# Mirrored tokens in the Fourier branch, column strips, and half of the values projected inside the attention

## The chip, the cores and the metric

One Trainium2 chip, eight cores, one kernel. Each core computes 2048 of the 4096 tokens of one of four sequences; two cores share a sequence and exchange nothing. The metric is the device time in microseconds (us) of the slowest core. It was 1118.21 us before the change (median of three runs, 1116.96 to 1119.69).

## The reference

```
h = RMSNorm(x);  z = h @ w_in             # NA q/k/v | Fourier u | memory q | 3 gates
y_na  = NeighbourhoodAttn2D(q, k, v) @ w_na_o     # 8 heads x 64, window of 8 rows x 16 columns, bias
y_f   = Re(FFT2_{position, group channel}(u)) @ w_f    # 4 groups x 128 channels, 4096 positions
y_mem = CrossAttn(q, RMSNorm(mem)) @ w_mem_o      # 4 heads x 128, 256 memory tokens
x = x + (sig(g_na)*y_na + sig(g_f)*y_f + sig(g_mem)*y_mem) @ w_out
x = x + relu(RMSNorm(x) @ w_ff1)^2 @ w_ff2
```

The 4096 tokens are a grid of 64 rows and 64 columns. A core owns 32 rows. Its attention needs the queries of these and the keys and values of these and four rows more (18 tiles of 128 keys). The Fourier transform needs u of all 4096 tokens, and only its real part is wanted.

## The kernel before, in words

The order of the work is written out by hand in one program for each engine, with semaphores between them; no planner moves anything. All PSUM use is by eight named banks.

**First stage** (the list `ITEMS`). Tokens come in 17 blocks of 256 (one of them memory), are squared (L933), summed by TensorE (L563), and scaled by VectorE (`token_scale`, L1156) into `HT`, which holds all normalised tokens. TensorE takes one item after the other: values (`v`, 18 items of eight 512-column products, L615), keys and queries (`k`, `q`, L620), keys and values of the memory (`mk`, `mv`). Keys and queries are normalised over ScalarE and VectorE. The memory items stand 24 items ahead of the end of the list.

**Attention** (the loops over `s`, one for each engine). There are 64 steps: four pairs of heads by 16 tiles of queries. In step s TensorE issues, in this order: the scores of tile s (`scores`, L679, three to five 256-column products), half a slot of filling work (`slot_in`, L654, four 512-column products), the outputs of tile s-2 (`outputs`, L692), in every second step the row transform of a slot (`slot_out`, L665), and the turn of tile s-3 (`turn_outputs`, L699), which needs VectorE's divided outputs. ScalarE takes the exponentials (L1038). VectorE does in its step s: in even steps the copy of a slot's bank to SBUF (L1253), then reciprocal (L1259) and division (L1263) of tile s-3, then the product of tile s's exponentials with the bias (L1277).

The filling is the Fourier branch: 32 slots, one for every pair of columns of tokens, each eight products of 512 columns with the tokens `HT[:, k, i:4096:32]` as weights, then one product with the row table. `slot_in` fills slot (s+2)//2 in step s, half in each of two steps; the copy of slot s//2 is in step s. The transformed rows go through a DRAM scratch (64 stores, two loads) while the memory attention runs.

**Columns** (`column_dft`, L774): 20 groups of eight products of 64 columns turn the gathered rows into the real result `Z`; `column_copies` (L1146) writes each group to SBUF in three pieces.

Behind it stand the gates (L842, L853, L856), the output projection (L883) and the feed-forward (L906, L918), which the change leaves alone.

## Time and profile before

| | us |
|---|---|
| median of three runs | 1118.21 |
| span of the profiled execution, slowest core | 1115.1 |
| median less that span (the execution's own time is not listed apart) | 3.1 |
| first stage, to the last value item | 0 to 153.3 |
| attention, first score to the end of step 63 | 156.1 to 282.1 |
| column transform | 345.4 to 356.7 |
| gates, projection, feed-forward | 357 to the end |

The profile is of one execution on the slowest core. Busy time is the union of an engine's instructions; a matmul's duration is its latency, while the next one starts much earlier, so its pace is read from a row that merges several. PE is TensorE's matmul, PEld its weight loads, DVE VectorE, ACT ScalarE. What stands behind "<-" in brackets ended the idle time before the instruction.

### The profile page before, as it was taken

To read this page: it belongs to the slowest core of one execution; us is meant where nothing else is said; L and a number is where in the kernel's file an instruction comes from. 1 tells how busy PE (TensorE), PEld (TensorE's weight loads), DVE (VectorE), ACT (ScalarE), POOL (GpSimd) and SP (SyncE) were. 2 spreads that over 40 slices of the span, in tenths; PEclk is the share of its full clock that TensorE was granted. 3 is DMA by queue.
4 is the path that set the end of the run, shared out by engine and by line. 5 is a ranking of instruction groups with operands and counts; after the bars stand their busy time and mean duration, and the time that the engine had idled before them with its cause. 6 is when DMAs were issued, how large, how long until landed. Compare 5 with 4: busy or idle time off the path is not lost.

```text
span 1115.1 us, 18239 instructions; the slowest of 8 cores (1113.1 to 1115.1 us)
## 1 busy us (share of the span) xinstructions
PE 1065.1 (96%) x5588; PEld 521.9 (47%) x5698; DVE 570.0 (51%) x1004; ACT 539.8 (48%) x979; POOL 91.8 (8%) x236
## 2 busy tenths in 40 slices
PE   3899999999988999999999999999999999999998
PEld 2445456666435444444444444444444444444443
DVE  3577866677667444444444462707070707070707
ACT  3688989998796222222222446060606070606060
POOL 0000154440320000000000000000000000000000
PEclk9999999999999999999999999999999999999999
DMA  9675635471693822122201810040404040404008
GB/s 267 212 206 189 189 68 89 87 124 47 114 207 92 141 38 38 38 38 38 38 1 31 232 41 1 1 76 1 76 1 77 0 77 1 76 1 76 1 1 302
DMA packets 28859, 92.92 MB, mean 83 GB/s; under 512 B 2656, under 2 KB 15072, under 8 KB 21984
## 3 DMA queue, kind: packets, MB, share of 16 engines
q0 software_dynamic: 7648, 40.90, 21.6%
q1 hardware_dynamic: 21120, 50.86, 14.6%
q8 instruction: 50, 0.82, 0.3%
q14 instruction: 41, 0.34, 0.1%
HBM read 117.96 MB, written 12.58 MB: 117 GB/s over the span
## 4 chain that ended last, share of the span: by engine, by line
PE 82%; ACT 8%; issue 5%; DVE 3%; DMA 1%; SPq 0%; ACTq 0%; DVEq 0%
PE ps L906 20%; PE ps L918 20%; PE ps L842 15%; PE ps L856 5%; PE ps L883 5%; PE ps L654 3%; PE ps L853 2%; PE ps L620 2%; ACT arena L1038 2%; PE ps L615 2%; PE ps L679 1%; DMA arena<-xT 1%; PE ps L710 1%; ACT arena L1069 1%; PE ps L774 1%
## 5 line engine op out<-in xcount | busy, mean ns | idle before, releaser
L1362 DVE TENSOR_TENSOR arena<-ps,arena 128x512 f32<-128x512 f32 x256 | 176.7, 691 | 255.5 <-PE ps L918 222.8
L906 PE MATMUL ps<-arena 128*128 128x512 bf16 x1004 | 221.6, 379 | 1.1
L918 PE MATMUL ps<-arena 128*128 128x512 bf16 x1003 | 221.2, 379 | 1.1
L1135 ACT ACTIVATE arena<-ps 128x512 f32<-128x512 f32 x128 | 76.3, 596 | 242.8 <-PE ps L906 242.4
L842 PE MATMUL ps<-arena 128*128 128x512 bf16 x752 | 179.9, 379 | 0.8
L918 PEld LDWEIGHTS ps<-arena 128*128 128x128 bf16 x1024 | 100.2, 98 | 120.8
L906 PEld LDWEIGHTS ps<-arena 128*128 128x128 bf16 x1024 | 100.1, 98 | 120.9
L1101 ACT ACTIVATE arena<-ps,vec 128x512 f32<-128x512 f32 x96 | 66.0, 687 | 181.3 <-PE ps L842 181.3
L1327 DVE TENSOR_TENSOR arena<-arena,ps 128x512 f32<-128x512 f32 x96 | 66.1, 688 | 132.1 <-PE ps L856 95.2
L842 PEld LDWEIGHTS ps<-arena 128*128 128x128 bf16 x768 | 75.1, 98 | 90.4
L1137 ACT ACTIVATE arena<-arena 128x512 bf16<-128x512 f32 x128 | 80.5, 629 | 12.1 <-ACT arena L1135 0.4
L1038 ACT ACTIVATE arena<-ps 128x512 bf16<-128x512 f32 (+1 forms) x136 | 72.5, 615 | 1.4 <-PE ps L679 1.2
L654 PE MATMUL ps<-arena 128*128 128x512 bf16 x238 | 62.3, 382 | 6.7 <-ACT arena L1049 2.6
L856 PE MATMUL ps<-arena 128*128 128x512 bf16 x251 | 65.1, 379 | 1.9 <-issue 1.7
L1277 DVE TENSOR_TENSOR arena<-arena 128x1024 bf16<-128x1024 bf16 (+2 forms) x64 | 45.7, 715 | 34.3 <-ACT arena L1038 17.2
L883 PE MATMUL ps<-arena 128*128 128x512 bf16 x251 | 59.7, 379 | 0.2
L1156 DVE SCALAR_TENSOR_TENSOR arena<-arena,vec 128x256 bf16<-128x256 f32 x136 | 55.4, 480 | 8.3 <-ACT arena L942 8.2
L620 PE MATMUL ps<-arena 128*128 128x512 bf16 x250 | 59.0, 379 | 0.5
L1333 DVE TENSOR_TENSOR arena<-arena 128x512 f32<-128x512 f32 x64 | 44.3, 692 | 6.7
L654 PEld LDWEIGHTS ps<-arena 128*128 128x128 bf16 x256 | 33.0, 146 | 21.4 <-issue 11.4
L526 POOL DMA_DIRECT2D arena<-w_ff x7 | 3.7, 529 | 449.0 <-PE ps L918 362.6
L856 PEld LDWEIGHTS ps<-arena 128*128 128x128 bf16 x256 | 25.0, 98 | 32.0 <-issue 2.0
(123 smaller groups left out, 1059.9 us busy)
## 6 DMA issues: line engine op xcount, KB each, us to landing
arena<-xT SPq DMA_DIRECT2D x22, 1024.0 KB, 9.2
arena<-w_ff POOLq DMA_DIRECT2D x16, 1024.0 KB, 13.7
arena<-w_gate POOLq DMA_DIRECT2D x8, 1024.0 KB, 8.9
y<-arena SPq DMA_DIRECT2D x15, 512.0 KB, 3.1
arena<-w_qkv SPq DMA_DIRECT2D x6, 1024.0 KB, 15.1
arena<-nabias_e POOLq DMA_DIRECT2D x4, 1024.0 KB, 10.9
xscratch<-arena SPq DMA_DIRECT2D x64, 64.0 KB, 2.3
arena<-xscratch SPq DMA_DIRECT2D x2, 2048.0 KB, 31.1
```

Of the source, the lines that this page charges most:

```text
L620: ins = e.matmul(out, lhsT=w, rhs=h_rows(k, 8 * a, 8), start=(k == 0), stop=(k == 7))
L654: ins = e.matmul(out, lhsT=HT[:, k, i:4096:32], rhs=wu[:, k, :], start=(k == 0), stop=(k == 7))
L842: ins = e.matmul(pg[:], lhsT=gws[s][:, br, k, :], rhs=h_rows(k, 8 * tb, 8), start=(k == 0), stop=(k == 7))
L856: ins = e.matmul(py[:], lhsT=wos[s][:, br // 2, k, :], rhs=att[:, k, tsl], start=(k == 0), stop=(k == 3))
L883: ins = e.matmul(out_bank(w)[:], lhsT=wout[:, k, d * 128:(d + 1) * 128], rhs=mT[:, k, tb * 512:(tb + 1) * 512], start=(k == 0), stop=(k == 7))
L906: ins = e.matmul(ff_bank(g)[:], lhsT=w1s[s][:, k, fc * 128:(fc + 1) * 128], rhs=h2T[:, k, tb * 512:(tb + 1) * 512], start=(k == 0), stop=( ...
L918: ins = e.matmul(ff_bank(g)[:], lhsT=w2s[s][:, fc, d * 128:(d + 1) * 128], rhs=aTs[s][:, fc, tb * 512:(tb + 1) * 512], start=(fc == 0), st ...
L1038: e.activation(out=PTr[par][:, bi * 512:bi * 512 + ncol], in_=ps[SCORE_BANKS[use % 4]][:, 0:ncol], func=AF.Exp).then_inc(a_e, 1)
L1135: e.activation(out=t, in_=ff_bank(48 * grp + i)[:], func=AF.Relu).then_inc(a_rl, 1)
L1137: e.activation(out=aTs[s][:, fc, tb * 512:(tb + 1) * 512], in_=t, func=AF.Square).then_inc(a_at, 1)
L1327: e.tensor_tensor(out=sg, in0=sg, in1=gate_banks(idx)[1][:], op=ALU.mult).then_inc(v_m, 1)
L1362: e.tensor_tensor(out=x1[tb][:, d, :], in0=ff_bank(g)[:], in1=x1[tb][:, d, :], op=ALU.add).then_inc(v_f2, 1)
```

## The change

- Tokens are stored by strips of 16 columns. A core's own 2048 tokens and the mirrored 2048 of the other rows (row 63-r, column 64-c) stand 2048 apart in `HT`. When a block of the other half is scaled, VectorE adds the own tokens to it (`v_he`).
- The Fourier branch then projects 17 groups where it had 32 slots. For 15 of them TensorE first makes 260 columns from the sums (kind "a"); VectorE replaces the sums by differences (`difference`, stride 16); two or more steps later TensorE makes the other 252 columns from the differences (kind "b"). Columns 0 and 32 are done whole, first as sums ("h"), then as differences ("o").
- The row transform combines two groups in three products (17 transforms). The column transform has 20 groups of four products of 128 columns, and three extra ones, with `column_copies` in one or two pieces. The scratch has 32 stores.
- Value items hold two token tiles and four heads: 10 items in the first stage. The values of heads 4 to 7 for tiles 0 to 15 are projected in the attention (kind "v", eight 256-column products a step).
- The table `FILL` says which piece TensorE does in step s, in the place of `slot_in`. VectorE's work on the piece stands in the same step s of its own loop, ahead of the reciprocal and the division.

```diff
-SLOTS = [("f", i) for i in range(30)] + [("q", 0), ("f", 30), ("q", 1), ("f", 31)]
+FILL = {s: ("v", f) for f, s in enumerate([0, 1, 2, 3] + list(range(5, 28, 2)))}
+for _p in range(3):
+    for _n, _at in ((0, 4), (1, 8)):
+        FILL[8 * _p + _at], FILL[8 * _p + _at + 2] = ("a", 2 * _p + _n), ("b", 2 * _p + _n)
+FILL[28], FILL[30] = ("a", 6), ("b", 6)
+for _p in range(4):
+    for _n, _at in ((0, 32), (1, 35)):
+        FILL[6 * _p + _at], FILL[6 * _p + _at + 2] = ("a", 7 + 2 * _p + _n), ("b", 7 + 2 * _p + _n)
+FILL.update({56: ("h", 0), 57: ("h", 1), 58: ("q", 0), 59: ("q", 1), 60: ("o", 0), 61: ("o", 1), 62: ("q", 2), 63: ("q", 3)})
+ROWS_AT = {10: 0, 11: 1, 18: 2, 19: 3, 26: 4, 27: 5, 30: 6, 37: 7, 38: 8, 43: 9, 44: 10, 49: 11, 50: 12, 55: 13, 56: 14, 62: 15, 63: 16}
...
             for s in range(68):
                 if s < 64:
                     scores(s)
-                if s < 66:
-                    slot_in((s + 2) // 2, s % 2)
+                if s in FILL:
+                    fill(s)
                 if 2 <= s < 66:
                     outputs(s - 2)
...
-                if s % 2 == 0 and s // 2 < 34 and SLOTS[s // 2][0] == "f":
-                    slot_out(s // 2)
                 if 3 <= s < 67:
                     turn_outputs(s - 3)
+                if s in ROWS_AT:
+                    row_dft(ROWS_AT[s])
...
+                elif kind in ("a", "b"):
+                    out = ps[BANK_OF["u", i]][:, 0:260] if kind == "a" else ps[BANK_OF["u", i]][:, 260:512]
+                    if kind == "a":
+                        wait_bank("u", i)
+                        e.wait_ge(v_he, 8)
+                        e.wait_ge(v_wu, 8)
                     else:
+                        e.wait_ge(v_ho, i + 1)
+                    for k in range(8):
+                        ins = e.matmul(out, lhsT=HT[:, k, 2048 + COLS[i]:4096:16], rhs=wu[:, k, 0:260] if kind == "a" else wu[:, k, 260:512], start=(k == 0), stop=(k == 7))
+                    ins.then_inc(p_a if kind == "a" else p_u, 1)
...
+            def difference(x):
+
+                other = HT[:, :, 2048 + x:4096:16]
+                e.scalar_tensor_tensor(out=other, in0=HT[:, :, x:2048:16], scalar=2.0, in1=other, op0=ALU.mult, op1=ALU.subtract).then_inc(v_ho, 1)
+
+            def copy_u(i):
+                e.wait_ge(p_u, i + 1)
+                if i >= 4:
+                    e.wait_ge(p_x, 1 + max(n for n, of in enumerate(ROWS_OF) if i - 4 in of))
+                e.tensor_copy(out=Ur[i % 4], in_=ps[BANK_OF["u", i]][:]).then_inc(v_u, 1)
+
             for s in range(67):
...
+                kind, i = FILL.get(s, ("", 0))
+                if kind == "v" and i % 2 == 1:
+                    t = i // 2
+                    e.wait_ge(p_v, t + 1)
+                    src = ps[BANK_OF["v", t]][:].rearrange("p (f h d) -> p f h d", f=2, h=4)
+                    e.tensor_copy(out=Va[:, 2 * t:2 * t + 2, 4:8, 0:64], in_=src).then_inc(v_v, 1)
+                elif kind == "a":
+                    e.wait_ge(p_a, i + 1)
+                    difference(COLS[i])
+                elif kind == "b":
+                    copy_u(i)
+                elif kind == "h" and i == 1:
+                    copy_u(15)
+                    difference(0)
+                elif kind == "o" and i == 1:
+                    copy_u(16)
...
+                if n >= HALO_BLK:
+
+                    i = 7 if n == HALO_BLK else n - 10
+                    e.wait_ge(v_h, 8 * n + 8)
+                    other = hm.rearrange("p k (c t) -> p k c t", c=4) if n == HALO_BLK else strips(1, i)
+                    e.tensor_tensor(out=strips(1, i), in0=strips(0, i), in1=other, op=ALU.add).then_inc(v_he, 1)
...
-                pos = z_bank(q)[:].rearrange("p (w j) -> p w j", j=16)
-                for jj in range(8):
+                pos = z_bank(q)[:].rearrange("p (w j t) -> p w j t", j=8, t=2)
+                for jj in range(4):
```

TensorE's order in the attention. Before, step 4; a step runs from a row of `scores` (L679) to a turn (L699):

```order
L679 MATMUL ps<-arena 128x256 [waits a_e]
L679 MATMUL ps<-arena 128x256
L679 MATMUL ps<-arena 128x256 [waits a_e]
L679 MATMUL ps<-arena 128x256
L654 MATMUL ps<-arena 128x512 [waits a_x]
L654 MATMUL ps<-arena 128x512 x3
L692 MATMUL ps<-arena 128x65 [waits v_pm,a_ot]
L692 MATMUL ps<-arena 128x65 x9
L665 MATMUL ps<-arena,cst 128x512 [waits v_u]
L699 MATMUL ps<-cst,onb 128x128 [waits v_on]
```

Now step 4, the first with a piece of kind "a" (L732 is `scores`, L689 the piece, L747 `outputs`, L754 the turn):

```order
L732 MATMUL ps<-arena 128x256 [waits a_e]
L732 MATMUL ps<-arena 128x256
L732 MATMUL ps<-arena 128x256 [waits a_e]
L732 MATMUL ps<-arena 128x256
L689 MATMUL ps<-arena 128x260 [waits v_v,v_he,v_wu]
L689 MATMUL ps<-arena 128x260 x7
L747 MATMUL ps<-arena 128x65 [waits v_pm,a_ot]
L747 MATMUL ps<-arena 128x65 x9
L754 MATMUL ps<-cst,onb 128x128 [waits v_on]
```

The half-slot has become a piece of eight products; the row transform (L665) has left the place ahead of the turn.

VectorE's order in the attention. Before, steps 6 and 7 (L1253 is the copy of a slot, L1259 and L1263 are reciprocal and division, L1277 the product with the bias):

```order
L1253 CAST arena<-ps 128x512 [waits p_u,p_x]
L1259 RECIPROCAL rc<-ps 128x2 [waits p_o]
L1263 TENSOR_TENSOR onb<-ps,rc 128x128 [waits p_ot,v_r]
L1277 TENSOR_TENSOR arena<-arena 128x1024 [waits a_nabi,a_e,p_o]
L1259 RECIPROCAL rc<-ps 128x2 [waits p_o]
L1263 TENSOR_TENSOR onb<-ps,rc 128x128 [waits p_ot,v_r]
L1277 TENSOR_TENSOR arena<-arena 128x1024 [waits a_nabi,a_e,p_o]
```

Now steps 6, 7 and 8 (L1320 is `copy_u`, L1328 the copy of values, L1314 the difference, L1346 and L1350 reciprocal and division, L1364 the product with the bias):

```order
L1320 CAST arena<-ps 128x512 [waits p_u]
L1346 RECIPROCAL rc<-ps 128x2 [waits p_o]
L1350 TENSOR_TENSOR onb<-ps,rc 128x128 [waits p_ot,v_r]
L1364 TENSOR_TENSOR arena<-arena 128x1024 [waits a_nabi,a_e,p_o]
L1328 CAST arena<-ps 128x2x4x64 [waits p_v]
L1346 RECIPROCAL rc<-ps 128x2 [waits p_o]
L1350 TENSOR_TENSOR onb<-ps,rc 128x128 [waits p_ot,v_r]
L1364 TENSOR_TENSOR arena<-arena 128x1024 [waits a_nabi,a_e,p_o]
L1314 SCALAR_TENSOR_TENSOR arena<-arena 128x8x128 [waits p_a]
L1346 RECIPROCAL rc<-ps 128x2 [waits p_o]
L1350 TENSOR_TENSOR onb<-ps,rc 128x128 [waits p_ot,v_r]
```

Each of the three steps has an instruction ahead of the reciprocal that waits for TensorE's piece of the same step (`p_u`, `p_v`, `p_a`).

## Rows read from the trace of the kernel before

**Rows 1.** The page: span of the profiled execution, busy time by engine.
```profile
span 1115.1 us, 18239 instructions; the slowest of 8 cores (1113.1 to 1115.1 us)
...
PE 1065.1 (96%) x5588; PEld 521.9 (47%) x5698; DVE 570.0 (51%) x1004; ACT 539.8 (48%) x979; POOL 91.8 (8%) x236
```

**Rows 2.** Busy time of each engine in five stretches (its columns in the first line).
```profile
core 6: us, PE busy (x) PEld busy (x) DVE busy (x) ACT busy (x) POOL busy (x), PEclk, DMA share, GB/s
27.00:96.50 69.50, 64.84 (x330) 32.81 (x338) 48.54 (x97) 53.08 (x78) 1.04 (x1) 0.98 0.70 203
96.50:153.30 56.80, 53.40 (x279) 27.27 (x283) 44.09 (x89) 48.66 (x78) 16.60 (x49) 1.00 0.57 163
156.10:282.10 126.00, 117.53 (x1080) 79.72 (x1101) 85.45 (x217) 117.20 (x291) 41.89 (x140) 1.00 0.47 85
282.10:288.90 6.80, 6.31 (x48) 3.48 (x46) 5.08 (x12) 1.14 (x6) 3.22 (x4) 1.00 0.10 23
345.40:356.70 11.30, 10.58 (x165) 9.33 (x165) 9.16 (x29) 7.17 (x24) 0.00 (x0) 1.00 0.34 83
```

**Rows 3.** Single lines, first and last start: key and query products, scores.
```profile
L620 PE MATMUL ps<-arena x250: 376/379/379, 32.5 to 143.6; 128*128 128x512 bf16 x125
L679 PE MATMUL ps<-arena x256: 269/272/273, 156.1 to 280.8; 128*128 128x256 bf16 x128
```

**Rows 4.** Timeline, 252.5 to 256: start us, us, engine, line, operation.
```profile
252.55 0.22 PE L699 MATMUL ps<-cst,onb 128*128 128x128 bf16 x1
...
252.60 0.49 PE L679 MATMUL ps<-arena 128*128 128x256 bf16 x3
...
252.88 0.56 DVE L1277 TENSOR_TENSOR arena<-arena 128x768 bf16<-128x768 bf16 x1 [0.66 <-ACT arena L1038]
252.93 1.03 PE L654 MATMUL ps<-arena 128*128 128x512 bf16 x4
253.35 0.16 DVE L1259 RECIPROCAL rc<-ps 128x2 f32<-128x2 f32 x1
...
253.62 0.29 DVE L1263 TENSOR_TENSOR onb<-ps,rc 128x128 bf16<-128x128 f32 x1
...
253.96 0.40 PE L692 MATMUL ps<-arena 128*128 128x65 bf16 x8
...
254.19 0.22 PE L699 MATMUL ps<-cst,onb 128*128 128x128 bf16 x1
...
254.25 0.71 PE L679 MATMUL ps<-arena 128*128 128x256 bf16 x5
...
255.21 1.06 PE L654 MATMUL ps<-arena 128*128 128x512 bf16 x4 [0.26 <-ACT arena L1049]
255.23 0.68 DVE L1253 CAST arena<-ps 128x512 bf16<-128x512 f32 x1
255.83 0.16 DVE L1259 RECIPROCAL rc<-ps 128x2 f32<-128x2 f32 x1
```

**Rows 5.** Groups by line and shape: count, busy us, mean ns, idle before and its releaser.
```profile
L1038 ACT ACTIVATE arena<-ps 128x512 bf16<-128x512 f32 x120 | 68.1, 636 | 1.4 <-PE ps L679 1.2
L1156 DVE SCALAR_TENSOR_TENSOR arena<-arena,vec 128x256 bf16<-128x256 f32 x136 | 55.4, 480 | 8.3 <-ACT arena L942 8.2
L1277 DVE TENSOR_TENSOR arena<-arena 128x1024 bf16<-128x1024 bf16 x48 | 34.7, 722 | 22.0 <-PE ps L692 17.1 <-ACT arena L1038 4.9
L654 PEld LDWEIGHTS ps<-arena 128*128 128x128 bf16 x256 | 33.0, 146 | 21.4 <-issue 11.4
L1339 DVE SCALAR_TENSOR_TENSOR arena<-arena,vec 128x512 bf16<-128x512 f32 x32 | 22.3, 745 | 5.5 <-ACT arena L1111 5.2
L1253 DVE CAST arena<-ps 128x512 bf16<-128x512 f32 x32 | 21.8, 682 | 0.3 <-PE ps L654 0.3
L679 PEld LDWEIGHTS ps<-arena 128*128 128x128 bf16 x256 | 21.5, 97 | 5.1 <-issue 1.6
L699 PE MATMUL ps<-cst,onb 128*128 128x128 bf16 x64 | 13.9, 217 | 1.0 <-DVE onb L1263 0.6
L1277 DVE TENSOR_TENSOR arena<-arena 128x768 bf16<-128x768 bf16 x8 | 4.5, 558 | 6.9 <-ACT arena L1038 6.9
```

More of the change, by code:

```diff
@@ L117, in h_block @@
+BANK_OF = {(kind, i): bank for kind, i, bank in FILL_BANKS}
+BEFORE = {}
+for _n, (_kind, _i, _bank) in enumerate(FILL_BANKS):
+    _was = [(k, i) for k, i, b in FILL_BANKS[:_n] if b == _bank]
+    BEFORE[_kind, _i] = _was[-1] if _was else None
 def h_block(n):
@@ L208, in build @@
         psb = [p[:].bitcast(BF16) for p in ps]
-        ident, blk64, ones, row_dft = cst[:, 0, :], cst[:, 1, :], cst[:, 2, :], cst[:, 3, :]
+        ident, blk64, ones, row_own, row_other, row_minus = (cst[:, n, :] for n in range(6))
         HT = reg(HT_OFF, 32768).rearrange("p (k t) -> p k t", k=8)
@@ L410, in sync_prog @@
             e.dma_start(out=cwf, in_=cwf_d).then_inc(d_cwf, 16)
[L411 removed]
+            for s in range(2):
                 e.wait_ge(d_xo[s], 32 * 8)
[L413 to L415 removed]
+            e.wait_ge(p_u, 17)
+            for par in range(2):
+                for a in range(2):
+                    o = 64 * par + 32 * a
+                    e.dma_start(out=upper[o:o + 32, 0:4, :], in_=xsc_d[:, a, par].rearrange("c (k j) e -> c k (j e)", k=4)).then_inc(d_xt, 16)
             def load_x(tb):
@@ L468, in copy_queries @@
+                for s in range(4):
+                    for n, (c, x) in enumerate(half_strips(4 + s)):
+                        part = QT[pr, hp, 512 * c + 64:512 * c + 448].rearrange("p (b r x) -> p b r x", b=3, r=8)[:, :, :, x:x + 8]
+                        ins = e.tensor_copy(out=dst[:, 4 + s:16:4, 64 * n:64 * n + 64].rearrange("p b (r x) -> p b r x", r=8), in_=part)
                 ins.then_inc(g_qc, 1)
@@ L660, in slot_out, with wait_bank @@
-            def slot_out(t):
-                kind, i = SLOTS[t]
-                out = ps[5 + t % 2][:]
-                if kind == "f":
-                    e.wait_ge(v_u, i + 1)
-                    e.matmul(out, lhsT=row_dft, rhs=Ur[i % 2], start=True, stop=True).then_inc(p_x, 1)
-                else:
-                    e.wait_ge(m_sq, i + 1)
-                    e.matmul(out, lhsT=ones, rhs=msq[i % 2], start=True, stop=True).then_inc(m_s, 1)
+            def wait_bank(kind, i):
+                was = BEFORE[kind, i]
+                if was is not None:
+                    e.wait_ge({"v": v_v, "u": v_u, "x": a_x, "q": m_ln}[was[0]], was[1] + 1)
@@ L1478, in _consts @@
 def _consts(hf):
-    c = np.zeros((128, 4, 128))
+    c = np.zeros((128, 6, 128))
     c[:, 0] = np.eye(128)
@@ L1483, in _consts @@
     c[:, 2] = 1.0
-    c[:, 3] = _row_dft(hf)
-    return _bf16(c)
+    own, other, first = _row_tables(hf)
+    c[:, 3], c[:, 4], c[:, 5] = own, other, -other
+    return _bf16(c), _bf16(first)
 def _vecs(norm1_g, norm2_g, mem_norm_g, b_gate, na_q_g, na_k_g, mem_q_g, mem_k_g):
@@ L1532, in make_in_maps @@
         edges, others = _na_tables(na_rpb, hf)
-        halves.append({"nabias_e": edges, "nabias_i": others, "ftab": _column_dft(hf), "consts": _consts(hf)})
+        consts, first = _consts(hf)
+        halves.append({"nabias_e": edges, "nabias_i": others, "ftab": _column_dft(hf), "consts": consts, "rowtab0": first})
     maps = []
```

508 lines of the change are left out of this document (278 added, 230 removed).

## The prediction

> **What bounds the kernel now.** I read the page first: the profiled execution spans 1115.1 us, and TensorE is busy for 1065.1 us of it [rows 1]. The median of the runs is 1118.2 us, 3.1 us above this span, and I carry that distance over unchanged. So time can only be won where TensorE works less or waits less, and it is lost wherever TensorE waits more. The busy time by stages comes next [rows 2]. The reader should see that in the first stage (27 to 153 us) and in the attention (156 to 282 us) no engine has much room. In the attention TensorE is busy for 117.5 us and ScalarE for 117.2 of 126.0 us, VectorE for 85.5. The gates and the feed-forward behind 357 us are not touched.
>
> The first and last score product mark the attention's 64 steps [rows 3]; a step takes 126.0 / 64 = 1.97 us. How a step runs is in the timeline [rows 4]. From one turn (L699) to the next, the step without a Fourier copy takes 254.19 - 252.55 = 1.64 us, all of it TensorE's issue. Paces follow from merged rows (length less one latency, over count less one): a 256-column product 0.109 us (five take 0.71, one takes 0.272), a 512-column one 0.217 (four take 1.03), a 65-column one 0.030 (eight take 0.40). So such a step is 4 x 0.109 + 4 x 0.217 + 8 x 0.030 + 0.05 = 1.6 us. VectorE ends its division (L1263) at 253.91, ahead of the turn at 254.19 that needs it. In the next step VectorE copies the Fourier bank (L1253 at 255.23) while TensorE has just begun the following half-slot (255.21). **What it copies was finished a step earlier, so it hardly waits**: 0.3 us in all for 32 copies [rows 5].
>
> **The change, part by part.**
>
> *First stage.* Eight value items of eight 512-column products leave it, 64 x 0.217 = 13.9 us of TensorE; all lay ahead of the memory items, which end at 96.5 us (24 items follow them before and after). The first key products start at 32.5 us [rows 3], behind five megabytes of tokens and weights where now four suffice. But ScalarE is busy for 53.1 us of 27 to 96.5 us and keeps that work. The best share that any engine reaches in the two windows is TensorE's 53.4 / 56.8 = 0.94. So the stretch can shrink to about 53.1 / 0.94 = 56.5 us: -13.0 us. Behind the memory items VectorE gets eight additions of 2048 bf16 elements. The nearest rows are the bias products, 558 ns for 768 elements and 722 for 1024 [rows 5], so 0.64 ns per element and 1.38 us for 2048: 11.0 us on 44.1. Then 55.1 / 0.94 = 58.6 us where 56.8 stood: +2.0. The bounds: no gain if the transfers, not TensorE, set the start (then about -1), and -17 if engines overlap perfectly. I take **-11.0 us**.
>
> *Between the stages.* Slot 0 is gone from 153.3 to 156.1 us, and nothing stands between the last value item and the first scores: result latency 0.27, VectorE's copy 0.68 and a hop of 0.06 remain. 2.8 - 1.1 = **-1.7 us**.
>
> *Attention, work.* Inside the 64 steps, 240 Fourier products of 512 columns (30 of the 32 slots; the first and the last lie outside) become 15 pairs of 260- and 252-column groups and two full ones, worth 136: 104 fewer, -22.6 us of TensorE. Entering are 128 value products of 256 columns, +14.0. ScalarE loses 15 copies (636 ns is its 512-column row, 9.5 us) and four bias pieces. VectorE loses 15 Fourier copies, gets eight value copies, and gets 16 differences. If only work counted, this stage would shrink.
>
> *Attention, order.* It does not run by work alone. In every step TensorE issues scores, then one piece of filling (eight 256-column products), then the outputs of two steps ago, then the turn of step s-3, which waits for VectorE's division. VectorE's queue has, in the same step s, the work on **that same piece of filling** ahead of the division. The difference or copy cannot begin until TensorE has finished the filling of this very step, and TensorE cannot turn until it and the division are over. Before, the copy was of a bank filled a step earlier. It is a round trip of PE, DVE and PE inside one step:
>
> - Filling done: 0.05 + 4 x 0.109 + 7 x 0.109 + 0.272 = 1.53 us after the step's start; VectorE starts at 1.59 (hop 0.06).
> - Copy: its successor starts 0.60 us after it (255.23 to 255.83). Reciprocal to end of division: 0.56 us (253.35 to 253.91) [rows 4]. Hop and turn: 0.08. A copy step takes 1.59 + 0.60 + 0.56 + 0.08 = **2.83 us**.
> - Difference: 1024 elements at a stride of 32 bytes in two operands, a form that the trace does not show. The nearest rows of its operation are 480 ns for 256 and 745 for 512 elements [rows 5]: 1.035 ns per element, so 1.28 us (1.20 to the next start). Its lower bound is the 0.72 us of the contiguous 1024-element product; the upper is double the slope, 2.33. I take 1.28, as it is the same operation. A difference step takes **3.43 us**.
>
> Counting the filling table: 15 difference steps (51.5 us); 15 copy steps (42.5); seven value-copy steps from step 3 on (19.8); step 57 with a copy and a difference (4.0); step 61 (2.8). Of the other 25, 15 carry filling without a same-step copy, or come before step 3, at 1.65 (24.8), and ten carry none at some 1.3 (13.0). The 17 row transforms stand behind the turn: 16 x 1024 columns and 384, 16 x 0.44 + 0.16 = 7.2 us. Sum **165.6 us against 126.0: +39.6**. The tail behind step 63 loses the last slot's eight products, 8 x 0.217: **-1.7**.
>
> TensorE's weights of the Fourier slots are read at a stride, and such a load took 146 ns where a close one took 97 [rows 5]. Both hide behind a 0.109 us product as long as loads overlap; if they did not, 30 groups x 8 x 0.04 = +9 us. I cost it at nothing.
>
> *Columns.* 160 products of 64 columns took 11.3 us with VectorE's copies close behind (9.2 busy) [rows 2]. Now there are 83 of 128 columns, and copies in one or two pieces where there were three. At the same pace per product (0.07) they take 5.8 us; at the same pace per column, 11.3. I take 7.3: **-4.0 us**. The scratch transfers halve and were hidden.
>
> Sum: -11.0 - 1.7 + 39.6 - 1.7 - 4.0 = +21.2. On the span, 1136.3; on the median, **1139.4 us**.
>
> **The Trainium skill on the difference.** The stride of the differences crosses 32 bytes at every element. By the Trainium skill, SBUF — State Buffer, "Door 1: The DMA port swizzle", SBUF is read in lines of 16 bytes and each access that crosses to a new line pays a penalty, so bf16 may stride over eight elements at most for free. By that rule the differences come out dearer than 1.28 us; the slower load of strided weights points the same way.
>
> **Rivals.**
>
> *Dear differences (slower still).* If each element costs double, a difference takes 2.33 us. All 16 stand in the round trip: +16 x 1.06 = 17 us, 1156.4 us. For it: 146 against 97 ns. Against: those are loads of another engine, which hide.
>
> *The round trip hides, work decides (faster).* If VectorE's turn on the filling came before TensorE needs the division, each stage would run at its busiest engine's share. TensorE's 117.5 - 22.6 + 14.0 = 108.9 us at its share of now, 0.93, is 117.1 us, -8.9. The sum would be -11.0 - 1.7 - 8.9 - 1.7 - 4.0 = -27.3: 1091 us. It decides once TensorE has over 1.2 us (0.60 + 0.56 + hop) to do between the end of the filling and the turn. In the timeline it has the outputs alone, 0.24 us, less the latency. Against it is the order of both queues; for it, that I may have misread a start that the trace of before cannot show.
>
> *The start gives nothing (slower).* If token transfers or ScalarE bind the first stage, its -13 shrinks to about -2: 1150 us. For it: ScalarE's share would be near 1.
>
> *Shorter stalls (about no change).* If a difference cost 0.72 us (-9), first stage and columns took their best values (-6 and -2.5), and five more steps overlapped (-5), 1117 us is left.
>
> **How the numbers follow.** Forecast 0.58; dear differences 0.14; start gives nothing 0.08; work decides 0.14; shorter stalls 0.06, split evenly between the three signs. A measurement of this kernel tells about 0.2% (2.2 us) from none. Slower by over 0.2%: 0.58 + 0.14 + 0.08 + 0.02 = 0.82. Same: 0.02. Faster: 0.14 + 0.02 = 0.16. The range leaves out the work-decides case and the outer edges of the others: from 1118, where the shortest stalls end, to 1160, a little above the dear differences. The likeliest case alone runs from 1122 (cheap differences, best start) to 1150.
>
> **What would show it.** Right: the stretch from first to last score near 163 us; steps of 3.4 and 2.8 us where the filling is a difference or a copy; the turn waiting for the division for 40 us or more in all, where it waited 0.6; ScalarE's share in the attention near 0.65. Memory items end near 83 us, first scores near 143. The difference's row gives its price: 1.28 or 2.3. Wrong: if the turn hardly waits and the step of a difference takes under 2 us, the round trip is not there and the kernel is faster. TensorE's granted clock was 1.00 throughout the attention, at its level of 2.4 GHz; a lower one there would be a loss that I have not counted.

## The result and the profile after

After the change the kernel takes 1269.41 us (median of four runs, 1269.36 to 1269.64) where the kernel before takes 1118.47 (four runs, 1116.96 to 1119.69): a ratio of 1.135, 95% interval [1.134, 1.137]. It is slower, as forecast, but by 151 us and not by 21, and far outside the range. The page after the change (span, busy time by engine, and the granted clock of TensorE in 40 slices, in tenths):

```profile
span 1267.8 us, 18276 instructions; the slowest of 8 cores (1263.4 to 1267.8 us)
...
PE 1094.6 (86%) x5767; PEld 557.3 (44%) x5767; DVE 645.8 (51%) x995; ACT 531.0 (42%) x923; POOL 82.5 (7%) x173
...
PEclk8899977887666899999999999999999999999999
```

The same five stretches as in [rows 2] (core, length, busy time of each engine, clock, DMA share):

```profile
27.00:98.20 71.20, 58.02 (x294) 29.80 (x293) 38.05 (x73) 46.71 (x74) 1.58 (x2) 0.87 0.62 163
98.20:158.70 60.50, 54.25 (x341) 32.59 (x339) 56.70 (x104) 52.25 (x82) 12.21 (x33) 1.00 0.58 176
165.10:438.40 273.30, 154.19 (x1254) 116.19 (x1255) 156.96 (x227) 112.81 (x250) 36.15 (x91) 0.75 0.15 27
438.40:444.70 6.30, 5.50 (x49) 2.88 (x48) 4.50 (x11) 1.58 (x5) 2.84 (x4) 1.00 0.43 117
499.80:510.90 11.10, 10.36 (x90) 8.84 (x89) 8.91 (x18) 6.70 (x14) 0.00 (x0) 1.00 0.34 114
```

| us | before | after | change | forecast |
|---|---|---|---|---|
| start of the first score | 156.1 | 165.1 | +9.0 | -12.7 |
| first score to end of step 63 | 126.0 | 273.3 | +147.3 | +39.6 |
| from there to the column transform | 63.3 | 61.4 | -1.9 | -1.7 |
| column transform | 11.3 | 11.1 | -0.2 | -4.0 |
| behind it, to the end of the span | 758.4 | 756.9 | -1.5 | 0 |

Together that is 152.7 us on the span; the distance from span to median is 1.8 us less than before, which leaves the 151 us. The attention holds nearly all of them, and no engine is full there: TensorE is busy for 154 of 273 us, VectorE for 157. What it waits for is in the groups by line (columns as in [rows 5]), and below them in three of TensorE's waits (in all, times, longest):

```profile
L1314 DVE SCALAR_TENSOR_TENSOR arena<-arena 128x1024 bf16<-128x1024 bf16 x16 | 75.4, 4716 | 33.2 <-PE ps L689 33.2
L754 PE MATMUL ps<-cst,onb 128*128 128x128 bf16 x64 | 16.1, 252 | 110.0 <-DVE onb L1350 110.0
L641 PE MATMUL ps<-arena 128*128 128x512 bf16 x256 | 65.9, 407 | 11.2 <-DVE arena L1276 9.8 <-DVE arena L1252 1.4
L1223 DVE TENSOR_TENSOR arena<-arena 128x2048 bf16<-128x2048 bf16 x8 | 9.8, 1225 | 0.8
```

```profile
PE ps L689 <- ACT arena L1105: 6.6, 4, 2.0
PE ps L698 <- ACT arena L1105: 1.6, 1, 1.6
PE ps L732 <- DVE arena L1230: 6.2, 1, 6.2
```

The first row is the difference: 4.72 us each where I took 1.28. The second is the turn: it now waits 110.0 us for VectorE's division in place of the 0.6 of before. The trace puts these waits on exactly 39 turns; the forecast had 15 + 15 + 7 + 2 = 39 steps with a round trip. The timeline shows one of each kind (start, duration, engine, line; the wait in brackets):

```profile
222.22 0.22 PE L754 MATMUL ps<-cst,onb 128*128 128x128 bf16 x1 [1.17 <-DVE onb L1350]
...
222.78 1.04 PE L669 MATMUL ps<-arena 128*128 128x256 bf16 x8
...
223.93 0.69 DVE L1328 CAST arena<-ps 128x512 bf16<-128x512 f32 x1 [1.20 <-PE ps L669]
...
225.15 0.29 DVE L1350 TENSOR_TENSOR onb<-ps,rc 128x128 bf16<-128x128 f32 x1 [0.46 <-DVE rc L1346]
...
226.28 1.08 PE L689 MATMUL ps<-arena 128*128 128x260 bf16 x8
...
227.47 4.87 DVE L1314 SCALAR_TENSOR_TENSOR arena<-arena 128x1024 bf16<-128x1024 bf16 x1 [1.38 <-PE ps L689]
...
232.46 0.29 DVE L1350 TENSOR_TENSOR onb<-ps,rc 128x128 bf16<-128x128 f32 x1
...
232.90 0.27 PE L754 MATMUL ps<-cst,onb 128*128 128x128 bf16 x1 [5.30 <-DVE onb L1350]
...
233.62 1.91 PE L669 MATMUL ps<-arena 128*128 128x256 bf16 x8
```

Read it from the turn at 222.22. TensorE ends its piece, VectorE starts on it (L1328, then L1314), divides, and only then TensorE turns. The step of a difference, from the turn at 225.59 to the one at 232.90, takes 7.3 us. The last row shows a second loss: behind the wait of 5.3 us the same eight products take 1.91 us, where they took 1.04 at 222.78. Not every wait does that: the 1.04 us stand behind a wait of 1.17 us. The stretches around the two give the clock:

```profile
222.40:224.10 1.70, 1.66 (x21) 1.40 (x20) 0.50 (x2) 1.55 (x4) 0.00 (x0) 1.00 0.00 0
233.20:236.00 2.80, 2.80 (x21) 2.14 (x20) 0.99 (x4) 1.15 (x3) 0.00 (x0) 0.50 0.01 3
```

That is TensorE's level of 2.4 GHz in the one and 1.2 GHz in the other. Over the whole attention the granted clock is 0.75.

### The profile page after: what moved, and what is told of

It reads as the page before. It is cut to its first block, busy times and chain, and to the rows that moved or that the text cites. A ratio compares the mean times of both kernels' runs of the same rounds, so it can differ in the third digit from the quotient of the medians.

```text
span 1267.8 us, 18276 instructions; the slowest of 8 cores (1263.4 to 1267.8 us)
## 1 busy us (share of the span) xinstructions
PE 1094.6 (86%) x5767; PEld 557.3 (44%) x5767; DVE 645.8 (51%) x995; ACT 531.0 (42%) x923; POOL 82.5 (7%) x173
## 3 DMA queue, kind: packets, MB, share of 16 engines
q1 hardware_dynamic: 18080, 45.85, 11.1%
## 4 chain that ended last, share of the span: by engine, by line
PE 78%; issue 10%; DVE 6%; ACT 4%; DMA 1%; DVEq 0%; SPq 0%; ACTq 0%
PE ps L975 17%; PE ps L963 17%; PE ps L899 13%; PE ps L940 4%; PE ps L913 4%; PE ps L732 3%; PE ps L689 3%; PE ps L641 3%; PE ps L910 2%; DVE arena L1217 2%; PE ps L669 2%; DVE onb L1350 1%; PE ps L603 1%; PE ps L754 1%; DVE rc L1346 1%
## 5 line engine op out<-in xcount | busy, mean ns | idle before, releaser
L963 PE MATMUL ps<-arena 128*128 128x512 bf16 x1024 | 222.6, 379 | 0.0
L975 PE MATMUL ps<-arena 128*128 128x512 bf16 x1024 | 222.3, 379 | 0.0
L899 PE MATMUL ps<-arena 128*128 128x512 bf16 x768 | 181.5, 379 | 0.0
L975 PEld LDWEIGHTS ps<-arena 128*128 128x128 bf16 x1024 | 100.4, 98 | 120.7
L963 PEld LDWEIGHTS ps<-arena 128*128 128x128 bf16 x1024 | 100.0, 98 | 121.0
L899 PEld LDWEIGHTS ps<-arena 128*128 128x128 bf16 x768 | 75.2, 98 | 90.3
L754 PE MATMUL ps<-cst,onb 128*128 128x128 bf16 x64 | 16.1, 252 | 110.0 <-DVE onb L1350 110.0
L1314 DVE SCALAR_TENSOR_TENSOR arena<-arena 128x1024 bf16<-128x1024 bf16 x16 | 75.4, 4716 | 33.2 <-PE ps L689 33.2
L641 PE MATMUL ps<-arena 128*128 128x512 bf16 x256 | 65.9, 407 | 11.2 <-DVE arena L1276 9.8
L913 PE MATMUL ps<-arena 128*128 128x512 bf16 x256 | 65.7, 379 | 0.0
L1364 DVE TENSOR_TENSOR arena<-arena 128x1024 bf16<-128x1024 bf16 (+2 forms) x64 | 44.8, 700 | 31.9 <-ACT arena L1091 31.2
L1080 ACT ACTIVATE arena<-ps 128x128 bf16<-128x128 bf16 (+1 forms) x64 | 16.9, 264 | 103.6 <-PE ps L754 103.6
L940 PE MATMUL ps<-arena 128*128 128x512 bf16 x256 | 60.2, 379 | 0.0
L732 PE MATMUL ps<-arena 128*128 128x256 bf16 x256 | 53.6, 348 | 6.2 <-DVE arena L1230 6.2
L754 PEld LDWEIGHTS ps<-cst,onb 128*128 128x128 bf16 x64 | 7.0, 109 | 114.2 <-issue 113.9
```

Source lines behind the costliest of these rows:

```text
L641: ins = e.matmul(out, lhsT=w, rhs=h_rows(k, 8 * a, 8), start=(k == 0), stop=(k == 7))
L732: ins = e.matmul(ps[SCORE_BANKS[use % 4]][:, (j % 2) * 256:(j % 2) * 256 + 256], lhsT=KT[:, hp, 128 * f:128 * f + 128], rhs=qzz[hp % 2][:, ...
L899: ins = e.matmul(pg[:], lhsT=gws[s][:, br, k, :], rhs=h_rows(k, 8 * tb, 8), start=(k == 0), stop=(k == 7))
L913: ins = e.matmul(py[:], lhsT=wos[s][:, br // 2, k, :], rhs=att[:, k, tsl], start=(k == 0), stop=(k == 3))
L940: ins = e.matmul(out_bank(w)[:], lhsT=wout[:, k, d * 128:(d + 1) * 128], rhs=mT[:, k, tb * 512:(tb + 1) * 512], start=(k == 0), stop=(k == 7))
L963: ins = e.matmul(ff_bank(g)[:], lhsT=w1s[s][:, k, fc * 128:(fc + 1) * 128], rhs=h2T[:, k, tb * 512:(tb + 1) * 512], start=(k == 0), stop=( ...
```

## The experiments

Each kernel was run beside the kernel before, which took 1117.8 to 1119.3 us in these runs. The others are single executions. Four executions of the kernel before lie between 1116.96 and 1119.69 us, so a difference of under 3 us between two of these kernels says nothing by itself. The quoted expectations name the kernels by number: e1 is the prices of the difference, e2 the difference behind the division, e3 the cheap difference, e4 both, e5 the packed writes, e6 no round trip, e7 the early casts, e8 the differences on GpSimd, e9 ScalarE's row copy first, e10 the value copies on ScalarE, e11 the additions on GpSimd, and e12 is without differences.

### What a difference costs by itself

To the kernel before, twelve operations of VectorE on 1024 bf16 elements were added at its end (from 1114 us on, the other engines done), three times each, one waiting for the other. Only the stride of the operands differs (here the one in place):

```diff
+            def cols(half, step):
+                return half[:, :, 0:128 * step:step]
+                after_last(e.scalar_tensor_tensor(out=cols(up, 16), in0=cols(lo, 16), scalar=2.0, in1=cols(up, 16), op0=ALU.mult, op1=ALU.subtract))
```

> The kernel before, with twelve VectorE instructions of 1024 bf16 elements (128x8x128) behind its last addition, three times over, each alone on its engine: the difference in place at strides of 1, 2, 4, 8 and 16 elements, then at 16 with only its reads, only its write or only one read strided, a subtraction and copies. The output is not changed. Theory S (the stride of 32 bytes is what made a difference cost 4.7 us): stride 16 in place takes 4 to 5 us here too, stride 1 takes 1.1 to 1.3 us, and the step up lies between two of the strides. Rival C (contention in the attention, with TensorE, ScalarE or GpSimd at work, made it dear): stride 16 takes 1.3 us here, like stride 1, as all other engines rest. By the Trainium skill, SBUF — State Buffer, 'Door 1: The DMA port swizzle', the step would lie beyond 8 elements (lines of 16 bytes).

The groups by line of this kernel: in place at strides 1, 2, 4, 8 and 16 (L1376 to L1380), then stride 16 in the reads alone (L1381) and in the write alone (L1382).

```profile
L1376 DVE SCALAR_TENSOR_TENSOR arena<-arena 128x1024 bf16<-128x1024 bf16 x3 | 3.7, 1221 | 0.2
L1377 DVE SCALAR_TENSOR_TENSOR arena<-arena 128x1024 bf16<-128x1024 bf16 x3 | 3.9, 1292 | 0.3
L1378 DVE SCALAR_TENSOR_TENSOR arena<-arena 128x1024 bf16<-128x1024 bf16 x3 | 7.3, 2423 | 0.7 <-DVE arena L1377 0.5
L1379 DVE SCALAR_TENSOR_TENSOR arena<-arena 128x1024 bf16<-128x1024 bf16 x3 | 14.6, 4851 | 0.3
L1380 DVE SCALAR_TENSOR_TENSOR arena<-arena 128x1024 bf16<-128x1024 bf16 x3 | 14.4, 4801 | 0.3
L1381 DVE SCALAR_TENSOR_TENSOR arena<-arena 128x1024 bf16<-128x1024 bf16 x3 | 6.0, 1990 | 0.3
L1382 DVE SCALAR_TENSOR_TENSOR arena<-arena 128x1024 bf16<-128x1024 bf16 x3 | 13.3, 4438 | 0.3
```

With nothing beside it the difference costs 4.80 us, so it is not contention. **The write at a stride is the price**: 4.44 us, against 1.99 for the reads and 1.22 for neighbours. My 1.28 us was right for packed elements and no others. The step lies between 2 and 4 elements (1.29 and 2.42 us), and from 4 to 8 it doubles again. The rule of the Trainium skill that the prediction quoted (SBUF — State Buffer, "Door 1: The DMA port swizzle") lets bf16 stride over eight elements for free; here four cost double and eight cost four times, so the measurement decides. The direction of that rule, dearer than packed, held. A second page of the Trainium skill is nearer for the reads: Vector Engine (DVE) Microarchitecture Reference, "The SBUF access granule: adjacent pairs", has 1.7 to 2.5 ns per element for another operation whose reads or write hop at every 4-byte element. The strided reads here come to 1990 / 1024 = 1.94 ns and lie within that; the strided write, 4438 / 1024 = 4.33 ns, is far above it.

### A cheap difference in the same place

Differences of 128 neighbouring tokens in place of every sixteenth. Same count, same waits; the Fourier branch's odd part is then computed from other tokens.

```diff
-                other = HT[:, :, 2048 + x:4096:16]
+                other = HT[:, :, 2048 + 128 * x:2176 + 128 * x]
```

> The changed kernel with each difference on 128 neighbouring tokens in place of 128 at stride 16: as many elements, but of the wrong tokens, so the Fourier branch's odd part is not computed. Order and waits stay. Theory of the prediction (a round trip of 2.8 to 3.4 us a step once the difference costs 1.2): the difference takes 1.2 us, 16 x 3.5 = 56 us go at once, and the granted clock in the attention rises back above 0.95 as the waits stay under 2 us, which gives another 20 to 35: 1175 to 1195 us. Rival (the lower clock has its own cause): the clock stays at 0.75 and the time is 1205 to 1215 us.

1197.84 us. The stretch of the attention:

```profile
165.50:366.80 201.30, 134.54 (x1253) 105.28 (x1263) 102.86 (x227) 111.99 (x250) 31.33 (x91) 0.86 0.20 37
```

The difference takes 1.23 us, the turn waits 55.1 us (in 39 steps again), and 72.0 of the 273.3 us are gone. Only 16 x (4.72 - 1.23) = 56 of them are VectorE's own work; the rest came back with the clock, 0.86 for 0.75. The clock did not rise above 0.95, as I had expected, and the time is 3 us above my range for it.

This kernel has the difference that the forecast assumed. Steps 4 to 7 take 3.73, 1.73, 2.93 and 3.01 us from turn to turn, where the forecast's formula gives 3.43, 1.65, 2.83 and 2.83. Its waits come to 15 x 1.78 + 22 x 1.18 + 2.4 + 1.2 = 56 us, against 55.1 measured. Put 4.72 us into the same formula and it gives 111, against 110.0 measured after the change. So the waits of the round trip were read rightly and sized rightly except for the price of the difference. The time of the stage was not: with the price right it is still 201.3 us long and not 165.6. TensorE is busy for 134.5 us, 21.5 more than at a clock of 0.97 (the last experiment), and waits 8.1 us for banks that ScalarE empties. Steps 38, 44 and 50, which have both, take 6.96, 6.12 and 7.86 us, where the formula with a row transform gives 3.9.

### The difference behind the division

VectorE makes the difference behind the product with the bias of its step, so that the turn of the same step no longer waits for it. Once with the difference as the change has it, once with the cheap one:

```diff
-                elif kind == "a":
-                    e.wait_ge(p_a, i + 1)
-                    difference(COLS[i])
...
+                if kind == "a":
+                    e.wait_ge(p_a, i + 1)
+                    difference(COLS[i])
```

> The changed kernel with the 15 differences of kind a moved behind the bias product of the same step, so no division waits for a difference of its own step; the copies stay where they are. If the round trip inside the step is a cost of its own beside the price of the difference, each of 15 steps loses its own wait and the next step takes over what VectorE still owes: 7.5 us for the pair of steps instead of 9 to 10, so 1235 to 1250 us. If only VectorE's work counts (4.7 us stands in the way wherever it is put), the time stays within 1262 to 1272 us.

> The two edits together (again without the odd part of the Fourier branch). With the differences at 1.2 us and behind the bias product, 15 steps lose a wait of some 1.8 us: 20 to 27 us under the kernel with cheap differences alone. If the round trip were not the second cost, the two would be within 5 us of each other.

With the dear difference: 1261.68 us, only 8 below the change, where I had expected 1235 to 1250. Its attention:

```profile
165.80:428.60 262.80, 160.86 (x1263) 119.80 (x1263) 157.54 (x227) 112.75 (x250) 41.17 (x92) 0.74 0.17 30
```

Step 4 fell from 7.25 to 1.94 us and step 5 rose from 3.20 to 6.02, so the pair takes 7.96 where 7.5 was expected. But the wait is now at the turn of step 5, and the products of steps 6 and 7 follow it at half pace: the two take 8.18 us in place of 6.59. Over the whole stage the turn waits 19 us less (91.0), and TensorE's products take 6.7 us more (160.9 for 154.2). The time is that of the rival, under which only VectorE's work counts (0.3 us below its range), but its reason is not shown by that: the waits did fall, and slower products took part of the gain back. Whatever takes VectorE 4.8 us in a kernel whose steps take 2 to 3 delays the next division, wherever it stands. With the cheap difference the same move gives what was expected: 1173.65 us, 24.2 less than without it; the turn waits 42.8 us and the clock is 0.93. An order helps only once the piece fits into a step.

### Packed writes

The result goes to a buffer of its own, `XD`, of neighbouring elements (two of 1024, in turn), and TensorE's second piece reads it there. Reads stay strided.

```diff
-                e.scalar_tensor_tensor(out=other, in0=HT[:, :, x:2048:16], scalar=2.0, in1=other, op0=ALU.mult, op1=ALU.subtract).then_inc(v_ho, 1)
+                e.scalar_tensor_tensor(out=XD[n % 2][:], in0=HT[:, :, x:2048:16], scalar=2.0, in1=HT[:, :, 2048 + x:4096:16], op0=ALU.mult, op1=ALU.subtract).then_inc(v_ho, 1)
```

> The changed kernel with each difference written to a packed buffer of 1024 elements (two of them in turn) and TensorE's second piece reading that buffer; reads, order and waits stay, and everything is computed. Only the write's stride goes. By the prices of e1 (4.80 us with all at stride 16, 1.99 with a packed write) a difference takes 2.0 us. If the price explains e3, the time is that of e3 plus 16 x 0.76 = 12 us, 1205 to 1215 us, and the granted clock of the attention lies between e3's 0.86 and the changed kernel's 0.75. If the strided reads matter in the attention as well, it stays above 1230 us.

1219.97 us, 49 less. Only the write's stride went, and with it the stride of the weights that TensorE's second piece loads. The difference takes 2.01 us, as in the experiment on prices (1.99); the attention is 221.3 us long at a clock of 0.82:

```profile
165.70:387.00 221.30, 143.86 (x1251) 108.10 (x1252) 115.80 (x227) 111.52 (x248) 32.42 (x91) 0.82 0.20 34
```

The time is 5 us above my range. The turn waits 68.3 us, 13 more than with the cheap difference, and that is the price that I had counted (16 x 0.78). The 9.3 us by which TensorE is busy longer (143.9 for 134.5) I had not.

### The casts of the weights earlier

The first stage of the change waits in three places (2.1, 3.9 and 3.9 us), 9.8 in all, for VectorE's casts of the key and query weights (L1276 above): they were timed against value items of which eight have gone. One line of numbers moves them:

```diff
-CAST_AFTER = {1: "ka", 5: "qa", 7: "qb"}
+CAST_AFTER = {1: "ka", 2: "qa", 5: "qb"}
```

> The changed kernel with the casts of the two halves of the query weights behind items 2 and 5 of the first stage in place of 5 and 7. Products waited 9.8 us for these casts. If that order is why the first stage did not shrink, the memory items end 8 us or more earlier than 98.4 us and the time falls by 6 to 12 us (1256 to 1262). If another chain (tokens, ScalarE) bounds the start, the time stays within 3 us of the changed kernel's.

1259.67 us, 9.7 less. The memory items end at 88.6 us (98.2 after the change, 96.5 before) and the first score starts at 155.4.

### No round trip

Packed differences, early casts, and a new order: the difference waits no longer for TensorE's first piece (it reads the sums, and nothing overwrites them now), it stands behind the product with the bias, and every copy stands behind the division.

```diff
-                if kind == "v" and i % 2 == 1:
...
-                    difference(i)
...
+                if kind == "a":
+                    difference(i)
```

> e5, and (1) a difference no longer waits for TensorE's first piece, as it overwrites nothing, and stands behind the bias product, (2) VectorE's copies of values and of Fourier groups stand behind the division of the step, (3) the casts of the query weights stand three and two items earlier. Everything is computed. If the round trip inside the step is what remains, the turn waits for under 15 us in all, steps run at VectorE's own work (2.1 to 2.2 us a step where differences and copies are), the attention takes 140 to 150 us and the clock is 1.00: 1130 to 1150 us. If something else (banks that wait for ScalarE, work) holds it, it stays above 1165 us.

1155.17 us, 5 above the top of what I expected, with a clock of 0.90 and not 1.00 in an attention of 169.1 us. It is 65 less than with packed writes alone, of which the casts are some 10; the parts of the new order were not run apart. The waits of TensorE in its attention (in all, times, longest):

```profile
PE ps L755 <- DVE onb L1340: 23.7, 20, 2.5
PE ps L710 <- DVE arena L1325: 6.6, 7, 1.1
PE ps L690 <- ACT arena L1106: 6.5, 4, 2.0
```

The turn (L755) still waits 23.7 us, since VectorE makes a difference of 2.04 us ahead of the next step's division. The third row is a round trip that I had not seen: a piece of kind "a" needs the bank of the row transform of the step before, ScalarE empties it only behind the exponentials of this step's scores, and TensorE waits 1.8 us. The change has it too, 6.6 us in four steps. The timeline shows what it costs:

```profile
250.37 0.60 PE L733 MATMUL ps<-arena 128*128 128x256 bf16 x4
252.78 1.93 PE L690 MATMUL ps<-arena 128*128 128x260 bf16 x8 [1.81 <-ACT arena L1106]
254.50 0.65 PE L748 MATMUL ps<-arena 128*128 128x65 bf16 x8
```

The piece behind the wait takes 1.93 us for 1.08 in the timeline above, and the outputs behind it 0.65 for 0.41: again half pace.

### ScalarE's row copy ahead of its exponentials

```diff
+                if s - 1 in ROWS_AT:
+                    i = ROWS_AT[s - 1]
+                    e.wait_ge(p_x, i + 1)
...
                 if s < 64:
...
-                if s - 1 in ROWS_AT:
```

> e6 with ScalarE's copy of a row transform ahead of the exponentials of its step in place of behind them. In steps 38, 44, 50 and 56 TensorE's piece waits for the bank that this copy frees (6.5 us in four waits in e6; these steps took 5.3 to 6.4 us). If this second round trip (TensorE, ScalarE, TensorE) makes them long, each falls to 3 to 4 us, and the time by 8 to 14 us from e6's 1155.2. If they are long for the lower clock or for VectorE, they stay above 5 us and the time within 3 us.

1152.48 us, where 8 to 14 less than 1155.17 were expected; the 2.7 are within what two executions differ by. The four steps did get shorter (step 38 from 5.89 to 3.73 us, 44 from 6.41 to 4.04, 50 from 5.71 to 3.74, 56 from 5.34 to 3.39: 8.5 us), but the turn waits 29.8 us where it waited 23.7: TensorE now comes sooner to the divisions that VectorE has late.

### Work moved to other engines

Three tries to take work from VectorE. The differences on GpSimd, in two operations:

```diff
+                e.tensor_tensor(out=made, in0=own, in1=both, op=ALU.subtract).then_inc(g_ho, 1)
+                e.wait_ge(g_ho, n + 1)
+                e.tensor_tensor(out=made, in0=made, in1=own, op=ALU.add).then_inc(v_ho, 1)
```

> e6 with the differences on GpSimd, as two packed-write operations each (own minus sum, plus own), in the pauses of its query copies. Everything is computed. Its rows price a strided read of 1024 elements there. If VectorE's work bounds e6, steps fall to 1.7 to 1.8 us and the time is 1105 to 1125 us, near or under the kernel before. If GpSimd takes over 5 us for a difference, TensorE waits for differences (the second piece has them as releaser) and the time is 1140 us or more.

1181.65 us. GpSimd takes 3.90 and 2.88 us for the two, beside the attention: over the 5 us of the second case, and the time is in its range. But the trace has no wait of TensorE for GpSimd's differences; the turn waits 44.1 us for VectorE, which gains nothing by the move. The timeline (GpSimd's first operation and VectorE's product with the bias, two pairs):

```profile
232.27 4.35 POOL L494 TENSOR_TENSOR arena<-arena 128x1024 bf16<-128x1024 bf16 x1 [0.21 <-POOL arena L482]
...
235.17 2.00 DVE L1383 TENSOR_TENSOR arena<-arena 128x1024 bf16<-128x1024 bf16 x1
...
243.34 3.83 POOL L494 TENSOR_TENSOR arena<-arena 128x1024 bf16<-128x1024 bf16 x1 [3.66 <-PE ps L717]
...
243.97 3.74 DVE L1383 TENSOR_TENSOR arena<-arena 128x1024 bf16<-128x1024 bf16 x1
```

The product with the bias takes 0.69 us where it is alone. Here the first one ends at 237.17, 0.55 us behind GpSimd's end at 236.62, and the second at 247.71, 0.54 behind GpSimd's at 247.17: VectorE stands until GpSimd's operation is over. The mean of the 48 products of 1024 elements is 1.75 us, against 0.72 in the kernel of 1155.17 us: 49 us of VectorE in place of the 33 that were taken from it. By the Trainium skill, SBUF — State Buffer, "Who interferes with whom", the two engines share a pair of ports that one of them holds for a whole instruction, an operation of VectorE with both inputs in SBUF among them; the trace agrees, 3.74 us for 0.69.

The copies of values on ScalarE, and each difference made one group ahead:

> e9 with the copies of the values on ScalarE (eight, 0.6 us each) and each difference one group earlier, in the step behind that of its predecessor's first piece. VectorE loses 5.5 us, its long steps lie where it has no copy. If VectorE's own work bounds the steps (2.07 us a step on average), the turn's wait falls below 12 us and the time by 5 to 12 us from e9's. If not, it stays within 3 us.

```diff
-                    e.tensor_copy(out=Va[:, 2 * t:2 * t + 2, 4:8, 0:64], in_=src).then_inc(v_v, 1)
+                    e.activation(out=Va[:, 2 * t:2 * t + 2, 4:8, 0:64], in_=src, func=AF.Copy).then_inc(v_v, 1)
```

1157.40 us, no gain (1152.48 without it), and the turn waits 31.5 us. Neither of the two cases describes that. The next took the eight additions to GpSimd as well:

```diff
+                e.tensor_tensor(out=strips(1, i), in0=strips(0, i), in1=other, op=ALU.add).then_inc(v_he, 1)
+                e.wait_ge(v_he, n - HALO_BLK + 1)
```

> e10 with the eight additions of mirrored tokens of the first stage on GpSimd. VectorE loses 9.8 us there. If they are why the second half of the first stage takes 65 us from the last memory item to the first scores where it took 60 us before the change, the first scores come 5 to 8 us earlier and the time falls as much. If an addition costs GpSimd over 6 us, the queries are copied late, and the first scores come no earlier.

1168.12 us: an addition takes GpSimd 4.05 us, VectorE 1.23, and VectorE's scalings beside them take 725 ns on the mean of 80 where they took 508. The first score starts at 165.4 us where it was 156.6. It came no earlier, though an addition stayed under the 6 us that I had named as the condition for that.

### Without the differences

The kernel of 1152.48 us with its 16 differences left out; the second pieces multiply the sums once more, and the Fourier branch's odd part is not computed. TensorE's products are the same; the second pieces load their weights at a stride again. (The expectation says 32 differences; there are 16.)

```diff
-                if kind == "a":
-                    difference(i)
-                elif s == 56:
-                    difference(15)
```

> The previous best order (difference not waiting for its round trip, row copy first) with the 32 differences left out altogether: TensorE's second pieces multiply the sums once more, so the odd part of the Fourier branch is not computed, and all other work is as before. The version with differences took 1152.5 us, about 34 above the kernel before. Theory that VectorE's work for the differences (15 of them in long steps, 2.0 us each, some 30 us) is what is left: 1115 to 1125 us, turns waiting below 10 us in all for VectorE, granted clock in the attention at 0.97 or more. Rival, that the waits of the steps' order and of the PSUM banks hold it and the clock falls with them whatever VectorE has to do: above 1135 us, with the clock still at 0.90 to 0.95.

1123.43 us: 29.1 less for 32.7 us of VectorE's work, inside the theory's 1115 to 1125. Its attention, and its longest waits:

```profile
155.30:290.30 135.00, 113.01 (x1253) 94.11 (x1264) 83.70 (x211) 109.27 (x250) 31.41 (x91) 0.97 0.29 56
```

```profile
PE ps L751 <- DVE onb L1336: 5.9, 12, 1.7
PE ps L706 <- DVE arena L1321: 5.9, 7, 1.0
```

So most of what keeps the best order above the kernel before goes with the differences' own 2 us in steps of 2: their work, the waits behind it, and the clock, which was 0.93. Even with them free, the kernel is 5.6 us above the one before of the same chip (1117.81), in one execution of each: the attention is 135.0 us long, not 126.0, though TensorE's busy time fell from 117.5 to 113.0. What the projections saved is less than the extra waits took. None of the versions beats the kernel before.

## Why the prediction was wrong

**Right: the sign, and the waits of the round trip.** TensorE and VectorE run a round trip inside one step, in 39 steps, and the turn pays for it. With a difference of 1.23 us the formula gives the sum of the waits within 1 us, and steps 4 to 7 within 0.3 us. It does not give the length of the stage, which is 35.7 us above it even then: with the price right the kernel took 1197.84 us, still above the range of 1118 to 1160. So a right price alone would not have saved the forecast.

**Wrong: the price of the difference, +55 us.** The step "I take 1.28, as it is the same operation" took a slope from packed rows, and its upper bound "double the slope, 2.33" was too low by half: 4.72 us. In the round trip that is 16 x 3.44 = 55.0 us; the turn waits 110.0 us, and 55.1 with the cheap difference. The row that spoke for a high price was in my hands, strided weight loads at 146 ns against 97 [rows 5], and so was a rule of the Trainium skill; I gave the case 0.14 and bounded it by a factor for which I had no row. Packing the write, which leaves VectorE's reads strided, took 49 us off.

**Wrong: the clock taken as constant, some 41 us.** I had named a lower clock as "a loss that I have not counted". TensorE's busy time in the attention is 154.2 us at a clock of 0.75, and 113.0 at 0.97 in the kernel without differences, with the same products: 41 us of slower products. Some 20 of them came with the dear difference (154.2 for 134.5 us), and 21 stay with the cheap one, from the waits that the forecast had itself, and the bank's. Waits of over 1 us in 39 of 64 steps were in my own forecast, so the question stood open on the page. Before the change there was no such row of waits, and the clock was 1.00 [rows 2].

**Missed: the bank's round trip over ScalarE, 8 us.** 6.6 us in four pieces of kind "a" and 1.6 in the first "h" piece. I followed VectorE's queue and not ScalarE's. Taken away by itself, in the order with packed differences, this wait gave no gain clear of noise, since the turn then waited longer. 55 + 41 + 8 = 104 of the 107.7 us by which the attention missed; the last 4 stay unassigned.

**Wrong: the first stage, +9.0 to the first score where -12.7 was forecast.** I took the time from ScalarE's busy share, and what bound was a chain: three waits, 9.8 us in all, for VectorE's casts, placed for the old list of items, and a clock of 0.87 in that stretch (0.98 before). Moving the casts gave 9.6 us. The additions were cheaper than the forecast, 1.23 against 1.38 us. But the last takes stand behind the last block's scaling and addition in VectorE's queue, and the first score waits 6.2 us for them; "nothing stands between" was wrong. The 9.6 and the 6.2 are 16 of the 21.7 us by which the start missed; the rest was not taken apart. The rival that the start gives nothing was nearer than the forecast, for another reason.

**Wrong: the columns, -0.2 us for -4.0.** Of my two bounds, the pace per column was the right one. The two groups, before and after:

```profile
L774 PE MATMUL ps<-arena 128*128 128x64 bf16 x160 | 9.9, 246 | 0.7 <-DVE arena L1146 0.4
L829 PE MATMUL ps<-arena 128*128 128x128 bf16 x80 | 9.6, 309 | 0.7 <-DVE arena L1198 0.6
```

By their busy time a product of 64 columns took 0.06 us and one of 128 takes 0.12, so half the products of double width take nearly as long. Three of my 83 have 32 columns and not 128. Why the pace goes by columns here was not tested. Between attention and columns, -1.9 for -1.7 stands, and so does the rest at nothing (-1.5). Two roundings in the working are loose, and neither matters: 58.6 less 56.8 is 1.8, put as 2.0, and 0.27 + 0.68 + 0.06 is 1.0, put as 1.1.

**The rivals.** The dear differences, 1156 us, had the right cause at a third of its size: in place the difference costs 3.44 us more than I took, not 1.06. "Work decides" would have been 1091 us; even without the round trip and without any difference the kernel takes 1123.43.

## What to carry to other kernels

Before a change puts an operation into a form that the trace does not show, price that form by itself, above all a strided write; and take the upper bound from a measured form, not from a factor. Where two engines hand work to and fro inside one step, follow the queue of each engine. Count the slower products behind long waits as a cost of their own, and look in the trace for which waits they follow: here they stood behind one of 1.8 us, and not behind one of 1.2. A table of times or due items that was tuned for one list of work has to be read again when items leave it.

## What the runs showed of the hardware

- A write at a stride is far dearer for VectorE than a read: 1024 bf16 elements take 1.22 us packed, 1.99 with one or both reads strided, 4.44 with a strided write, 4.80 with both (stride 16). A plain copy shows the same: 1.08 us with the read strided, 2.31 with the write. At stride 2 there is hardly a price (1.29), at 4 it is double (2.42), at 8 as high as at 16 (4.85).
- Behind a wait of 5.3 us TensorE ran the same products at half pace (1.91 us for 1.04; granted clock 0.50 for 1.00), and behind one of 1.8 us too (1.93 us for 1.08; 0.50). Behind one of 1.17 us it ran them at full pace. The mean clock of the attention is 0.75 with 110 us of waits at the turn, 0.86 with 55 and 0.97 with 6. It goes by more than their sum: 0.93 with 43 us (the cheap difference behind the division), 0.90 with 24 us and the bank's four waits of up to 2.0 us, and 0.93 with 30 us and without those four.
- GpSimd takes 3.90 us for 1024 elements with both reads strided and 2.88 with one; VectorE does the whole difference in 2.01. And an operation on GpSimd is not free for VectorE: its product with the bias, 0.69 us alone, lasts to 3.74 us when GpSimd has begun first.
